# Two-layer streaming encoder trunk on one core: the residual add of a layer border moved from VectorE to GpSimd

**Profile.** How to read it: one execution, slowest core, us unless ns; L and a number is a source line. 1 busy time by engine, 2 the same in 40 slices (tenths; PEclk the granted TensorE clock), 3 DMA queues, 4 the chain that set the end, 5 groups by cost and what they waited for, 6 DMA issues and landing times.

```text
span 2838.9 us, 46935 instructions
## 1 busy us (share of the span) xinstructions
PE 2743.9 (97%) x18628; PEld 2598.0 (92%) x18628; DVE 1787.7 (63%) x2943; ACT 1437.0 (51%) x2337; POOL 520.6 (18%) x487
## 2 busy tenths in 40 slices
PE   8999999999998999999999999999999999999998
PEld 6999999888988998999999999988888889889998
DVE  3544648866789553476654446697767875536765
ACT  4433536467545564465443335455665556545543
POOL 1000206232213320020010001243322133102000
PEclk9999999999999999999999999999999999999999
DMA  4333333343543343345543333333444433433654
GB/s 171 131 122 126 127 130 124 133 139 129 176 127 112 129 143 115 119 143 178 181 146 120 133 119 134 121 131 133 142 150 156 117 109 133 149 107 119 199 180 134
DMA packets 107706, 389.34 MB, mean 137 GB/s; under 512 B 19776, under 2 KB 42176, under 8 KB 76768
## 3 DMA queue, kind: packets, MB, share of 16 engines
q1 hardware_dynamic: 106448, 383.65, 40.3%
q10 hardware_dynamic: 1040, 2.69, 0.2%
HBM read 376.10 MB, written 10.19 MB: 136 GB/s over the span
## 4 chain that ended last, share of the span: by engine, by line
PE 83%; DVE 8%; ACT 4%; issue 2%; POOL 2%; DMA 0%; SPq 0%; DVEq 0%; POOLq 0%; ACTq 0%
PE ps L1684 24%; PE ps L1686 23%; PE ps L1685 23%; POOL proj_a L1247 2%; DVE wr L321 2%; PE ps L1054 1%; ACT wr L314 1%; PE ps L818 1%; PE ps L906 1%; PE ps L1010 1%; DVE shared L1391 1%; PE ps L1040 1%; DVE shared L1399 1%; PE ps L1065 1%; PE ps L1025 1%
## 5 line engine op out<-in xcount | busy, mean ns | idle before, releaser
L314 ACT ACTIVATE wr<-stage 128x1024 fp32r<-128x1024 f32 (+1 forms) x668 | 693.0, 1038 | 1184.1 <-PE ps L1686 1168.5
L321 DVE TENSOR_TENSOR wr<-stage,wr 128x1024 fp32r<-128x1024 f32 (+1 forms) x668 | 827.8, 1239 | 159.8 <-ACT wr L314 155.3
L1684 PE MATMUL ps<-hr_a,wr 128*128 128x384 f32 x1904 | 654.9, 344 | 7.7 <-DVE hr_a L502 2.9
L1686 PE MATMUL ps<-hr_a,wr 128*128 128x384 f32 x1904 | 639.6, 336 | 0.0
L1685 PE MATMUL ps<-hr_a,wr 128*128 128x384 f32 x1904 | 639.5, 336 | 0.0
L1684 PE MATMUL ps<-hr_b,wr 128*128 128x256 f32 x1904 | 554.3, 291 | 12.0 <-DVE wr L321 10.5
L1686 PE MATMUL ps<-hr_b,wr 128*128 128x256 f32 x1904 | 542.4, 285 | 0.0
L1685 PE MATMUL ps<-hr_b,wr 128*128 128x256 f32 x1904 | 542.4, 285 | 0.0
L1684 PEld LDWEIGHTS ps<-hr_b,wr 128*128 128x128 f32 x1904 | 369.0, 194 | 22.2 <-DVE wr L321 12.3
L1684 PEld LDWEIGHTS ps<-hr_a,wr 128*128 128x128 f32 x1904 | 359.2, 189 | 21.9 <-issue 6.0
L1685 PEld LDWEIGHTS ps<-hr_b,wr 128*128 128x128 f32 x1904 | 369.2, 194 | 1.4 <-issue 1.4
(11 more groups left out here) (330 smaller groups left out, 3814.6 us busy)
## 6 DMA issues: line engine op xcount, KB each, us to landing
stage<-in_wgu SPq DMA_DIRECT2D x176, 1024.0 KB, 4.9
stage<-in_wd SPq DMA_DIRECT2D x128, 512.0 KB, 4.2
stage<-in_w_in SPq DMA_DIRECT2D x48, 1024.0 KB, 5.0
stage<-in_wd SPq DMA_DIRECT2D x64, 384.0 KB, 3.6
stage<-in_w_out SPq DMA_DIRECT2D x16, 1024.0 KB, 4.9
proj_a<-in_ic SPq DMA_DIRECT2D x16, 256.0 KB, 5.4
free_b<-bias_table SPq DMA_DIRECT2D x16, 256.0 KB, 4.4
free_b<-in_kc SPq DMA_DIRECT2D x16, 256.0 KB, 4.9
```

The costliest lines, as they stand in the source:

```text
L314: act.activation(split_of(b, 0), raw_of(b), ACT.Copy).then_inc(w_hi, 1)
L321: dve.tensor_tensor(split_of(b, 1), raw_of(b), split_of(b, 0).bitcast(F32), ALU.subtract).then_inc(w_lo, 1)
L1684: pe.matmul(out, hi[:, k], v[:, 0, k], start=(n == 0), stop=False)
L1686: mm = pe.matmul(out, lo[:, k], v[:, 0, k], start=False, stop=(n == b.nk - 1))
```

**Timings so far.**

| engine | busy us | share of the span |
|---|---|---|
| TensorE (PE) | 2743.9 | 97% |
| VectorE (DVE) | 1787.7 | 63% |
| ScalarE (ACT) | 1437.0 | 51% |
| GpSimd (POOL) | 520.6 | 18% |

**Computes.**

```
def rms_norm(x, g):
    y = x * rsqrt(mean(x * x, axis=-1, keepdims=True) + EPS)
    return y * g

def half_ffn(x, norms, w_gu, w_down):          # D_MODEL 1024, D_FF 2816
    h = rms_norm(x, norms[0])
    g, u = split(h @ w_gu, 2)
    return x + 0.5 * rms_norm((silu(g) * u) @ w_down, norms[1])

def trunk_layer(x, ...):
    x = half_ffn(x, norm_ffn1, ...)
    m = token_mixer(rms_norm(x, norm_mix[0]), ...)   # w_in, attention / recurrence / conv, w_out
    x = x + rms_norm(m, norm_mix[1])
    return half_ffn(x, norm_ffn2, ...)
```

**Modification.** The add of the branch to the residual leaves VectorE's tick and becomes a GpSimd instruction; GpSimd's add to the running sum of squares, which stood in that tick, now stands one tick later, behind the next add. VectorE keeps the scaling of the branch and the split of x.

```diff
             def pool(self, pool, tick):
                 g, k = self.g, tick - 3
+                if 0 <= k < KD and self.ys:
+                    pool.wait_ge(*self.scaled.at(k + 1))
+                    pool.tensor_tensor(g.x[:, k], g.x[:, k], g.y[:, k], ALU.add).then_inc(self.x_ready.sem, 1)
+                k -= 1
                 if 1 <= k < KD - 1 and self.pre is not None:
                     pool.wait_ge(*self.squared.at(k + 1))
                     if k >= 2:
...
                         if self.ys:
                             if k + 1 < KD:
                                 self.scale_y(dve, k + 1)
-                            dve.wait_ge(*self.scaled.at(k + 1))
-                            dve.tensor_tensor(g.x[:, k], g.x[:, k], g.y[:, k], ALU.add).then_inc(self.x_ready.sem, 1)
                         else:
```

**Effect.** New time over old: 1.0061, so slower.

The changed kernel takes 2856.05 us (median; 2854.37 to 2860.5) against 2839.07 us before in the same comparison: ratio 1.0061, 95% interval [1.0044, 1.0079]. It is slower by 17 us. The profiled execution took 2854.37 us, its span is 2852.6 us, 13.7 us more than before.

The account below looks back on a forecast made before the run. TensorE was taken to set the time nearly everywhere, VectorE at borders of A beside B's blocks. Losses of 4 us (A's fast borders), 4 us (seven others) and about 1 us (last border) made about 9 us: 2848 us, range 2833 to 2868.

Parts of the forecast that it names:

- one moved add costs VectorE 0.78 us at a bound border and gives back 0.55: At A's two fast borders, taken as VectorE-bound, each moved add loses about 0.23 us: 2 x 8 x 0.23 = 4 us.
- seven other borders have a narrower margin and lose 4 us: At seven other borders, the same 0.23 us loss: 13 us if all were VectorE-bound, a third taken, 4 us.
- the last border costs about 1 us more: At the last border, eight GpSimd adds in a row, 0.67 us each against VectorE's 0.42, beside the scaling: about 1 us.
- the way to a faster time, GpSimd's adds falling into gaps, 2828 us: Adds hold nothing up: fast borders regain 9 us, others 2 us; chance of faster by over 0.2%: 0.17.

**Why the prediction was right in its direction and wrong in its reason.**

**The main cause.** The kernel became slower by 17 us (ratio 1.0061) mainly because of where the moved add stands in GpSimd's program. In four borders of B, at two ticks a weight block beside blocks of A, the add stands behind GpSimd's branch sum (its running sum of squares of A's branch) for the block of A just finished, and so behind TensorE, VectorE's emptying and ScalarE's square of that block; ScalarE's and VectorE's next instructions, the weight split of a coming block among them, stand behind the add. With only the order changed, the border's add and sum ahead of the branch sum in GpSimd's program, the ratio fell to 1.0014 [1.0004, 1.0024]: about 13 of the 17 us (11 us between the two medians). With the add back on VectorE in these four borders alone, and their sum without its lag, it was 0.9995 [0.9986, 1.0005].

**Forecast 2848 us (2833 to 2868), slower.** The direction was right and the time, 2856.05 us, inside the range, but the sum did not hold term by term: one of its two main terms had the wrong sign, and the wait that made the loss is not in it. That the total came out near is in good part luck.

**Step: one moved add costs VectorE 0.78 us at a bound border and gives back 0.55, so the two fast borders of A (two ticks a block) lose 4 us.** They gained 1.9 us each. The hold-up (VectorE's instruction lasts longer because a GpSimd instruction runs beside it) is real: in the kernel before, the weight split took 2.02 us beside GpSimd, 1.22 us without. The mistake was to count one hold-up for each GpSimd instruction. In these borders no weight split took over 2.05 us, 0.83 us more than alone, which is less than one GpSimd add of 1.00 us: an operation on two SBUF operands was held up by one GpSimd instruction at most. The change took two such operations, the adds, out of each block there; with GpSimd busy all the time the weight split was still 2.02 us, the split of x 0.60 to 0.85 us, and GpSimd itself took 1.32 to 2.00 us where it needs 1.00. That the gain comes from VectorE's own adds is seen where it keeps them: with as many further GpSimd adds put in, on constants, the same two borders lost 3.7 us together. The Trainium skill says (SBUF — State Buffer, Who interferes with whom) that a VectorE instruction with two SBUF inputs contends with a GpSimd instruction that reads SBUF, and (same page, SBUF: two separate sides) that whichever of the two starts first has the shared pair of ports for its whole instruction. With that the trace agrees: 1.22 us became 2.02 us behind a GpSimd add of 1.00 us that had started 0.06 us earlier, and the scaling, whose second tensor lies in PSUM, stayed at 0.60 us.

**Step: seven other borders have a narrower margin and lose 4 us, by the same hold-up.** (Nine others add a branch; it did not say which seven.) The four fast borders of B lost 15 us in the trace, and mainly not by hold-ups of VectorE but by its waiting: its idle time ahead of the split of x in these four rose from 0.7 to 35.5 us, all of it for ScalarE's high part, which waited 45.8 us for GpSimd's add. Part of the 15 us, about 1.5 us in each layer, is TensorE's clock, granted at 0.69 for a block behind its own waits, where it was 1.00 before. The prediction looked at hold-ups and not at what stands ahead of the add in GpSimd's program, though that could be read from the code: the branch sum is written ahead of the border's part of the same block.

**Where the hold-up did act as forecast.** In the border of A ahead of layer 1 the weight split went from 1.21 to 2.04 us in each of seven blocks, and six of them became 0.35 us longer (2.99 to 3.35 us, 3.82 to 4.17 us), the seventh 0.17 us, 2.3 us in all, of which 0.5 us came back; the forecast had 0.23 us a block. Another 2.8 us of the 4.9 us came from a block that took 6.15 instead of 3.34 us. A row of the changed kernel for most of that block (stretch, us, busy us of each engine, granted clock, DMA):

```profile
1298.00:1304.00 6.00, 6.00 (x30) 6.00 (x30) 1.40 (x3) 1.51 (x3) 0.00 (x0) 0.50 0.64 223
```

and of the kernel before, for the same block:

```profile
1293.00:1296.00 3.00, 3.00 (x28) 3.00 (x27) 1.17 (x3) 1.32 (x3) 0.00 (x0) 1.00 0.51 149
```

TensorE is busy throughout in both, at 0.50 of its clock after (the 1.2 GHz level) and 1.00 before (2.4 GHz). TensorE had waited 1.34 us at 1294.6 us in the changed kernel and 1.82 us at the same place before, so the wait next to it does not tell the two apart; why the clock fell in one and not in the other stays open. It fell in the same block with the border ahead of the branch sum (0.50), with GpSimd adds on constants put in (0.61) and with the sum's lag alone (0.68). In the kernel with the four borders of B put back it did not fall, and these 68 blocks lost 1.8 us instead of 4.9.

**Step: the last border costs about 1 us more.** It cost nothing: from the last emptying of PSUM to the end the two traces have 12.46 us each. GpSimd's eight adds took 5.50 us, 0.69 us each, beside the scaling; VectorE had needed about 0.73 us a step for scaling and add in turn.

**Step: the way to a faster time, GpSimd's adds falling into gaps, 2828 us.** A's fast borders did gain, 3.7 us of the 9 forecast for them, but through fewer operations of VectorE to hold up and not through gaps: GpSimd worked there without a break. With only A's borders and the slow and last ones of B moved, the kernel measured 0.9995 [0.9986, 1.0005] of before: no gain beyond the noise.

**What else was shown, and what was not.** With 96 GpSimd adds put in that no engine waits for, and VectorE's own kept, the kernel took 2859.66 us (1.0070 [1.0055, 1.0085]): hold-ups alone can cost as much as the change did, where VectorE gets no relief. With the sum's lag alone it was 1.0008 [0.9999, 1.0018]: not the main cause. What remains of the loss with the border ahead of the branch sum, 4 us, also went when the four fast borders of B got their adds back. In the trace each border beside the last down-projection still loses 1.1 us there, and the first block behind it 1.5 us, at a granted clock of 0.86 and 0.90 in the two layers, where it was 1.00 before. Whether hold-ups, the lag or GpSimd's longer add start this was not taken apart by a run of its own.

**What to carry to other kernels.**

When an instruction moves to an idle engine, read that engine's program around its new place: it inherits every wait that stands ahead of it there, and whatever waits for it inherits them too; a share of 18% busy says nothing of that. Put the work that others wait for ahead of the work that nobody is waiting for, as the border ahead of the branch sum, which was worth about 13 us here without an instruction added or removed. Price a neighbour's hold-ups by the operations that can be held up, not by the number of the neighbour's instructions.

**What the runs showed of the hardware that was not expected.**

VectorE's operations on two SBUF operands and GpSimd's adds appear to take turns, one each: in the borders, with GpSimd's adds of 128x384 in a row, VectorE's weight split of 1.22 us took at most 2.05 us, and GpSimd's sum of 1.00 us took up to 2.0 us when such a split was under way. Neither figure leaves room for two such instructions of the other engine ahead of one. So the hold-up goes both ways, and the busy time of either engine contains it: VectorE lost 46.6 us of adds, but only 24.5 us of busy time.
